# Two plain gathers and an addition on VectorE in place of a gather that accumulates

**Profile.** How to read it: one execution, slowest core, us unless ns; L and a number is a source line. 1 busy time by engine, 2 the same in 40 slices (tenths; PEclk the granted TensorE clock), 3 DMA queues, 4 the chain that set the end, 5 groups by cost and what they waited for, 6 DMA issues and landing times. The chain is left out here.

```text
span 1898.5 us, 19923 instructions
## 1 busy us (share of the span) xinstructions
PE 1615.5 (85%) x7254; PEld 1009.3 (53%) x7263; DVE 652.7 (34%) x1298; ACT 468.3 (25%) x1033; POOL 249.1 (13%) x334
## 2 busy tenths in 40 slices
PE   2899999999899897994999927998999995999960
PEld 0565796566478785353444413336887463444430
DVE  0101256326434356536111123123444755111117
ACT  1311101123354451121111104115555110111111
POOL 2000110000045432003101031000000003111102
PEclk9899878999999998996999967997999986999995
DMA  9222400242110004437799857442001153899945
GB/s 297 92 89 95 183 1 1 89 136 75 59 46 23 1 1 164 147 114 276 275 319 331 323 128 223 156 148 74 1 1 73 61 188 100 284 336 330 340 170 144
DMA packets 127523, 279.72 MB, mean 147 GB/s; under 512 B 19328, under 2 KB 21588, under 8 KB 127308
## 3 DMA queue, kind: packets, MB, share of 16 engines
q1 hardware_dynamic: 111660, 222.16, 33.5%
q0 software_dynamic: 14528, 52.21, 8.7%
q10 hardware_dynamic: 1248, 4.19, 0.6%
HBM read 245.70 MB, written 32.84 MB: 147 GB/s over the span
## 5 line engine op out<-in xcount | busy, mean ns | idle before, releaser
L2547 PE MATMUL PS<-SLOTS,Z 128*128 128x512 f32 x576 | 264.0, 613 | 26.0 <-DMA SLOTS<-in_w_down 21.6
L2547 PEld LDWEIGHTS PS<-SLOTS,Z 128*128 128x128 f32 x576 | 110.0, 196 | 159.8 <-issue 158.2
L2137 PE MATMUL PS<-HT,SLOTS 128*128 128x320 f32 x640 | 174.7, 434 | 0.0
L2137 PEld LDWEIGHTS PS<-HT,SLOTS 128*128 128x128 f32 x640 | 120.9, 190 | 51.8 <-issue 2.6
L2478 PE MATMUL PS<-SLOTS,HT 128*128 128x512 f32 x320 | 141.4, 600 | 1.3 <-ACT HT L1461 1.3
L2566 PE MATMUL PS<-SLOTS,Z 128*128 128x512 f32 x288 | 130.1, 595 | 4.4 <-DVE Z L1943 4.4
L2147 PE MATMUL PS<-SLOTS,HT 128*128 128x512 f32 x240 | 108.7, 611 | 4.2 <-issue 4.2
L2621 PE MATMUL PS<-SLOTS,HT 128*128 128x512 f32 x240 | 109.1, 610 | 0.9 <-DMA SLOTS<-in_w_qkv_odd 0.9
L1939 DVE TENSOR_TENSOR Z<-Z,PS 128x256 f32<-128x256 f32 x36 | 15.2, 421 | 263.1 <-ACT Z L1344 263.1
L2478 PEld LDWEIGHTS PS<-SLOTS,HT 128*128 128x128 f32 x320 | 60.6, 192 | 74.8 <-issue 73.3
L2566 PEld LDWEIGHTS PS<-SLOTS,Z 128*128 128x128 f32 x288 | 52.2, 191 | 57.4 <-issue 54.1
(11 more groups left out here) (408 smaller groups left out, 2399.9 us busy)
## 6 DMA issues: line engine op xcount, KB each, us to landing
SLOTS<-in_w_mod SPq DMA_DIRECT2D x24, 2048.0 KB
SLOTS<-in_w_gate SPq DMA_DIRECT2D x36, 1024.0 KB
SLOTS<-in_w_up SPq DMA_DIRECT2D x36, 1024.0 KB
SLOTS<-in_w_down SPq DMA_DIRECT2D x36, 1024.0 KB
expert_rows<-Z SPq DMA_DIRECT2D x36, 512.0 KB, 12.5
SLOTS<-in_w_in_even SPq DMA_DIRECT2D x8, 2048.0 KB
SLOTS<-in_w_qkv_odd SPq DMA_DIRECT2D x3, 2048.0 KB
h_rows<-Z POOLq DMA_DIRECT2D x10, 512.0 KB, 11.3
```

The costliest lines, as they stand in the source:

```text
L2137: i = pe.matmul(b[:, 0:320], w[:, k, m * P:(m + 1) * P], HT[:, k, 320 * h:320 * h + 320], start=(k == 0), stop=(k == KT - 1))
L2547: x = pe.matmul(PS[:, 2 + u, :].rearrange("p (m c) -> p m c", m=2), XGT[:, u, k, :], w[:, :, k, :], start=(k == 0), stop=(k == KT - 1))
```

**Timings so far.**

| what | value |
|---|---|
| median of three runs | 1895.87 us (1895.73 to 1896.87) |
| the profiled execution, its own time | 1900.35 us |
| its span | 1898.5 us |
| busy: TensorE, VectorE, ScalarE, GpSimd | 1615.5, 652.7, 468.3, 249.1 us |
| software DMA queue (q0) | 52.21 MB, 8.7% of 16 engines' span |
| gathers of L1002, issue to landing, shortest, median, longest | 4.3, 6.6, 8.7 us |

**Reference program.**

```python
def _hier_moe(h, w_grp, b_grp, w_er, b_er, w_gate, w_up, w_down):
    ...
    top_v, top_i = lax.top_k(le, TOP_K_IN_GROUP)          # two experts of a token
    w_sel = jax.nn.softmax(top_v, axis=-1) * g_w[:, None]
    e_idx = g_idx[:, None] * EXPERTS_PER_GROUP + top_i
    gates = jnp.einsum('tk,tke->te', w_sel, jax.nn.one_hot(e_idx, N_EXPERTS, dtype=f32))
    ...
    y = jnp.einsum('tef,efd->td', hid, w_down)
    return y.reshape(b, n, d)

# in reference(), for each layer l, context tokens (xp) and latent tokens (xs)
    xp = _layer_norm(DN_ALPHA * xp + mp[5] * _hier_moe(xp * (1 + mp[4]) + mp[3], *moe_w), ln_g[l, 1], ln_b[l, 1])
    xs = _layer_norm(DN_ALPHA * xs + ms[5] * _hier_moe(xs * (1 + ms[4]) + ms[3], *moe_w), ln_g[l, 1], ln_b[l, 1])
```

**Patch.** The second rows go to a buffer of their own, at columns 10240 to 15360 of `Z`, by gathers without an accumulation. Each tile's two gathers are issued one after the other with no wait between them. VectorE adds the two rows before it goes on as it did.

```diff
@@ -264,7 +264,7 @@
-        YG = Z[:, 0:5120].rearrange("p (t c) -> p t c", t=TILES)
+        YG = [Z[:, a:a + 5120].rearrange("p (t c) -> p t c", t=TILES) for a in (0, 10240)]
@@ -996,19 +996,10 @@
                 for u in range(3):
                     pool.wait_ge(ye_stored[u], 16 * tiles_in(u) * (l + 1))
 
-                def fetch(c, t):
-                    if c:
-                        pool.wait_ge(yg_gathered[t], 32 * l + 16)
-                    pool.indirect_dma_start(YG[:, t, :], None, yg_dram,
-                                            bass.IndirectOffsetOnAxis(ap=IDX[:, c, t:t + 1], axis=0),
-                                            compute_op=(ALU.bypass, ALU.add)[c]).then_inc(yg_gathered[t], 16)
-
-                fetch(0, 0)
-                fetch(0, 1)
                 for t in range(TILES):
-                    fetch(1, t)
-                    if t + 2 < TILES:
-                        fetch(0, t + 2)
+                    for c in range(2):
+                        pool.indirect_dma_start(YG[c][:, t, :], None, yg_dram, bass.IndirectOffsetOnAxis(ap=IDX[:, c, t:t + 1], axis=0))\
+                            .then_inc(yg_gathered[t], 16)
                 roots(2 * l + 1)
@@ -1984,8 +1975,9 @@
                 for it in range(TILES + 2):
                     if it < TILES:
-                        g = YG[:, it, :]
+                        g = YG[0][:, it, :]
                         dve.wait_ge(yg_gathered[it], 32 * (l + 1))
+                        done(tt(g, g, YG[1][:, it, :], ALU.add))
                         done(tt(g, g, BC[:, min(it, 1), :], ALU.mult))
                         done(stt(X[:, it, :], X[:, it, :], ALPHA, g, ALU.mult, ALU.add))
                         statistics(it)
```

**Estimate beforehand.** It took the path from the gathers over VectorE, with TensorE idle, to bound the end of each expert stage. 3.5 (end) + 3.2 (first-layer tiles) + 2 (weight loads) = 8.7 us off 1895.9: 1887.2 us, between 1884 and 1892.

**Effect.** Faster: a run takes 0.6% less time than it did.

| | median | runs | ratio to the kernel before, 95% interval |
|---|---|---|---|
| before | 1896.37 us | 6 (1893.67 to 1900.87) | |
| changed | 1885.6 us | 6 (1877.2 to 1895.47) | 0.994 (0.9914 to 0.9965) |

The changed kernel is 0.6% faster, 10.8 us by the medians. Single executions of both kernels differ by several microseconds already ahead of the first gather, where the two programs do the same work: in the two traces the first gather starts at 1113.61 before and at 1123.00 after. After, these are 1123.00 and 1842.27; before, 1113.61 and 1844.41.

The account below looks back on a forecast made before the run.

Parts of the forecast that it names:

- The end of the second layer: End of the second layer: VectorE resumes after the roots 7.3 us earlier, three further adds give back 3.7, net 3.5 us.
- the shortest landing of the old trace: Second layer's gathers: a plain gather lands in 4.3 us, so tile 0 is ready near 1850.2.
- The prediction's rival: Both layers: VectorE's passes stretch issues to 2.5 us, ten take 28 us, near 1911 us; slower given 0.03.
- The path behind the first layer: Behind the first layer: scaled tile for TensorE's fourth transposes 3.2 us sooner, plus 2 us from the modulation load wait.
- The 3.2 us: First layer: the scaled tile for the fourth transposes comes sooner, four more tiles' adds set against the earlier start.
- a shorter wait on the modulation weights: First layer: gathers land perhaps 8 us earlier, most of the 3.00 us modulation wait goes, counted as 2 us.
- Tiles or weights: First layer: SyncE's loads follow the earlier gathers, so qkv weights (0.93 us of wait) aren't later than the tiles.
- the alternation: Gathers, both layers: second row issued only after the first lands; removed, ten plain gathers take some 13 us of GpSimd.

**Why the prediction was right, and which of its terms were not.**

**What the gain is.** The change saves 7.9 us behind the first layer and 2.8 us at the end of the second, counted from each layer's first gather in the two traces, 10.7 us together; the medians differ by 10.8 us (1896.37 to 1885.6, ratio 0.994 with the interval 0.9914 to 0.9965). That the two agree so closely is chance: the interval allows 6.6 to 16.3 us. The forecast was 1887.2 us, between 1884 and 1892, and faster; the time came 1.6 us under it. It came so near partly because its misses went both ways: too much at the end, too little behind the first layer. The cause of the gain is that ten plain, independent gathers land in 17.6 us instead of 27.8. In the first layer SyncE can then start the next weight loads 10.1 us earlier, and TensorE no longer stands for these weights; in the second one VectorE gets to its tiles sooner.

**The end of the second layer: right mechanism, a little too large.** The prediction let VectorE pass the roots 7.3 us earlier, gave back 3.7 us for three additions, and came to 3.5 us (its terms make 3.6). Measured were 6.5 us earlier, three additions of 1.26 us, and 2.8 us in all. It had taken the shortest landing of the old trace, 4.3 us, for the first tile; the tile was ready 6.47 us after the first gather and not 5.8. VectorE's added passes cost what was forecast. The prediction's rival, in which VectorE's passes stretch the gathers' issues to 2.5 us and the kernel takes 1911 us, did not come: the issues stayed at 0.94 to 1.07 us while VectorE worked.

**The path behind the first layer: right direction, terms mis-sized.** The prediction let the scaled tile that TensorE's fourth transposes wait for come 3.2 us sooner, and counted 2 us for a shorter wait on the modulation weights, 5.2 together. The 3.2 us do not follow from its terms: its 7.3 us less four additions of 1.25 us make 2.3. Measured, VectorE passed the roots 5.7 us earlier in this layer, three additions lay ahead of that tile, and the transposes started 1.92 us sooner. The first product still started 3.06 us earlier, because TensorE also lost its wait of 0.93 us for the qkv weights; that this is close to 3.2 is luck. The wait for the modulation weights went from 3.00 us to none. Two gains were not in the sum: TensorE was granted a higher clock (0.87 over the first product, 0.79 before; then 1.00, 0.87 before), the first product took 8.07 us and not 9.03, and the modulation product with its bias row took 2.20 us and not 3.04. 3.06, 0.96, 3.00 and 0.84 make 7.9 us, up to the second product's start.

**Tiles or weights: the step held, but the weights were priced too low.** The prediction said that with earlier gathers the qkv weights would be no later than the scaled tiles, and so it was: in the changed kernel the first product follows the transposes with no wait. But it gave the tiles the larger share of the gain, and the runs give it to the weights. With the changed gathers, but the weight loads held to near their old time after the first gather (27.2 us against 17.6; 27.8 before), the tiles were as early as in the changed kernel, and TensorE stood 4.09 us for the qkv weights. The first product started 1.2 us later than before the change, the second one 6.7 us later than in the changed kernel, and no gain in the time was left clear of noise (ratio 0.9991, 0.9968 to 1.0015). The 1.2 us of the 7.9 that stayed came from the modulation product, whose weights were there 0.35 us earlier and which ran 0.84 us shorter, and not from the tiles. The other way round, with plain gathers but the wait between a tile's two gathers put back, the transposes came 1.4 us later than before, the loads started 4.3 us earlier, and 5.0 us were gained. Early tiles count only once the weights are early: from that kernel to the changed one the transposes come 3.3 us sooner and the second product 3.0 us. The old trace had shown only 0.93 us of wait for the qkv weights, because tiles and weights arrived nearly together: a path just behind the longest one hides in such a row.

**Why the gathers were slow: half of the step was wrong.** The prediction laid all of it on the alternation, in which each second gather waits for the first to land, and gave the accumulation no price. Each was tried alone. The columns give when the first layer's ten gathers had landed, counted from the first one, and what was gained over the kernel before:

| wait for the first row | addition | ten gathers landed | second product gained behind layer 0 | gained at the end |
|---|---|---|---|---|
| yes | by the transfer (before) | 27.8 us | 0 | 0 |
| yes | on VectorE | 23.4 us | 5.0 us | 0.0 us |
| no (all first rows sent first) | by the transfer | 24.2 us | 3.2 us | 1.0 us |
| no | on VectorE (changed) | 17.6 us | 7.9 us | 2.8 us |

Behind the first layer the two nearly add up; at the end neither alone brings the 2.8 us, as with the wait the earlier landings only pay for the additions. In the third row a tile's two gathers are five apart, so its 1.0 us is in part due to the order; plain gathers in that order were not run.

With the wait put back and the plain gathers kept, the time was 0.9973 of the kernel before (0.9947 to 0.9999); with the wait dropped and the addition kept in the transfer, 0.9981 (0.9958 to 1.0003). These intervals overlap, so the split is read from one trace of each kernel. An accumulating gather of 512 KB lands every 2.5 us, a plain one every 1.4 us. The Trainium skill, in DMA: Bandwidth & Descriptors, section Rules for kernel authors, says of an accumulating DMA that it "reads its destination and writes it later"; the traces fit that in so far as the accumulating gathers land at little more than half the pace of plain ones, but no run here shows what they spend that time on.

**What stays open.** The two traces differ in more than these 10.7 us. The first gather came 9.4 us later in the trace of the changed kernel, and the stretch from the second product to layer 1's first gather was 3.6 us shorter. In the three further traces that stretch was 670.9 to 675.9 us long (673.1 before, 669.5 after), and the first gather came between 1111.2 and 1115.2, with nothing changed in that part. The kernel with the weight loads held late has the changed kernel's code in both parts, and there the first gather came at 1111.2 and not at 1123.0, and the stretch took 675.9 us and not 669.5. So these differences are put down to the spread between executions, of which a part goes with TensorE's granted clock (0.96 before and 0.92 after in the stretch from 290 us to about 480). That no part of the 3.6 us is due to the change was not shown. Nor was it tried to let the weight loads of the kernel before start without waiting for the gathers.

**What to carry to other kernels.**

A transfer that added to its destination cost twice in this kernel: it had to wait for the row that it adds to, and it landed more slowly than a plain one (2.5 us against 1.4). Where the adding engine has time ahead of it, a second buffer and one addition (1.23 us for 128 x 1024) can be cheaper than both. Before a chain is shortened, look for what else is released by its end: here most of the gain depended on weight loads that waited for the last gather, and the first of these weights showed only 0.93 us of wait in the old trace.

**What the hardware showed that was not expected.**

- An accumulating gather of 512 KB landed every 2.5 us when five were queued with no wait, a plain one every 1.4 us, close to the 1.25 us at which GpSimd sends them. Over the ten gathers the DMA engines moved 297 GB/s in the changed kernel, 189 GB/s in the kernel before, and 216 GB/s with the accumulating gathers sent without a wait, at a busy share of 0.83, 0.84 and 0.90 (one row of each trace: stretch, its length, TensorE busy and instructions, granted clock, DMA share, GB/s):

```profile
1113.61:1141.37 27.76, 1.94 (x8) 0.50 0.84 189
```

```profile
1123.00:1140.63 17.63, 0.00 (x0) 0.50 0.83 297
```

```profile
1112.56:1136.79 24.23, 0.00 (x0) 0.50 0.90 216
```

- GpSimd's issue of a plain gather took 941 to 1074 ns in the changed kernel although VectorE worked beside it, and 1.91 us at most in the other traces; an accumulating one took about 1.54 us, and up to 2.5 us in the kernel before.
- The first product behind the gap cost 7.75 to 9.59 us in the five traces, for the same 16 instructions, at a granted clock of 0.91 to 0.74 averaged over it. It took 7.75 to 8.07 us in the three where TensorE came from its transposes without a wait for weights, 9.03 us after a wait of 0.93 us and 9.59 us after one of 4.09 us. Each of these times, multiplied by its clock, gives 7.0 to 7.1 us, and the later products that ran at 1.00 took 7.13 us: the whole difference goes with the clock.
